# Identity products in the waits of the norms, one opening adaLN set, an earlier root table and a gate applied at eviction

## What was changed

Four things. The four opening adaLN blocks become one set with one accumulation, one eviction, one turn and one modulation of four members; the first pair of FFN weights is loaded between the second and third of them, and GpSimd's further adaLN loads wait for the fourth. TensorE multiplies the identity by itself, into a bank that nobody reads then, at five places in the norms (6, 10, 3 after each of seven sums, 5 and 13 times at 512 tokens, half of that at 256; the first norm has none). A root of a constant is taken within each down, so that ScalarE's root table is loaded there. The gate is multiplied in as ScalarE evicts the sublayer's output, in two halves (latent and context have gates of their own), and VectorE's gated additions become one plain addition. Instructions of `norm_in`, `sum_squares`, `post_tile`, `post_norm`, `first_block` and the loads of `gate_up` are touched.

```diff
--- before.py
+++ after.py
@@ -28,12 +28,13 @@
 ADA_ORDER = ([(0, b) for b in (0, 2, 1, 3)] + [(0, b) for b in range(4, 2 * N_MOD)] + [(1, b) for b in range(2 * N_MOD)])
 FIRST_BLOCKS = 4
 BESIDE = {(0, 0): (4, 16), (0, 1): (16, 27), (1, 0): (27, 36)}
-ADA_SETS = [[o] for o in range(FIRST_BLOCKS)]
+ADA_SETS = [list(range(FIRST_BLOCKS))]
 for _a, _b in sorted(BESIDE.values()):
     ADA_SETS += [list(range(o, min(o + 4, _b))) for o in range(_a, _b, 4)]
 SET_OF = {o: n for n, members in enumerate(ADA_SETS) for o in members}
 SILU_AT, SILU_STEP = 6, 8
 SUMMED = 8
+WARM = (6, 10, 3, 5, 13)
 LATE_FROM = 2 * SUMMED + 1
 SUM_TILE = FT - 4
 EPS = 1e-6
@@ -170,6 +171,7 @@
         vec2 = [own(f"vec2_{la}", [P, N_VEC2]) for la in range(DEPTH)]
         silu_c = own("silu_c", [P, SILU_AT + SILU_STEP * (KT - 1) + 32])
         eps_col = own("eps_col", [P, 1])
+        eps_root = own("eps_root", [P, 1])
         assert cursor[0] <= nc.sbuf_top, (cursor[0], nc.sbuf_top)
 
 
@@ -400,7 +402,15 @@
             sp.dma_start(rows_x[:, 0:2, :], x.rearrange("a (t p) d -> p (a t) d", p=P)).then_inc(x_loaded, 16)
             sp.dma_start(rows_x[:, 2:4, :], ctx_in.rearrange("a (t p) d -> p (a t) d", p=P)).then_inc(x_loaded, 16)
 
+            def pair_loads(src, s, at):
+
+                for w in range(2):
+                    sp.dma_start(raw[s][:, w * DM:(w + 1) * DM].rearrange("p (k c) -> p k c", k=KT), src[w][:, :, at:at + P])\
+                        .then_inc(raw_loaded[s], 16)
+
             for o in range(FIRST_BLOCKS):
+                if o == FIRST_BLOCKS // 2:
+                    pair_loads([w[0].rearrange("(k p) f -> p k f", p=P) for w in ffn_w[0][0:2]], 0, 0)
                 b = ADA_ORDER[o][1]
                 sp.dma_start(ada_first[o][:], ada_w[0].rearrange("(k p) f -> p k f", p=P)[:, :, b * BLOCK:(b + 1) * BLOCK])\
                     .then_inc(first_loaded[o], 16)
@@ -413,9 +423,8 @@
                     for j in range(2):
                         s, k = (n0 + j) % 2, (n0 + j) // 2 + i
                         wait(sp, lo_ready[s], k)
-                        for w in range(2):
-                            sp.dma_start(raw[s][:, w * DM:(w + 1) * DM].rearrange("p (k c) -> p k c", k=KT),
-                                         src[w][:, :, bass.ds(i * (2 * P) + j * P, P)]).then_inc(raw_loaded[s], 16)
+                        if n0 + 2 * i + j > 0:
+                            pair_loads(src, s, i * (2 * P) + j * P)
                 steps(sp, FT // 2, body)
 
             def down(layer, q):
@@ -628,6 +637,7 @@
             pool.wait_ge(eps_ready, 3)
             nc.gpsimd.memset(add_pick[:, 7:8], 1.0).then_inc(ones_ready, 1)
             vectors()
+            pool.wait_ge(first_loaded[FIRST_BLOCKS - 1], 16)
             ada_run(BESIDE[0, 0])
             mixer_constants(0)
             gla(0)
@@ -656,7 +666,7 @@
             def ada_row_out(o):
 
                 if o < FIRST_BLOCKS:
-                    act.wait_ge(ada_summed, SET_OF[o] + 1)
+                    act.wait_ge(ada_summed, FIRST_BLOCKS)
                 elif summed(o):
                     act.wait_ge(ada_added, pairs_before(o + 1))
                 else:
@@ -679,8 +689,7 @@
                 mean_root(T, norm["sq_used"], norm["rms_ready"], KT * z + KT)
                 if z == 0:
                     vectors()
-                    for o in range(FIRST_BLOCKS):
-                        ada_row_out(o)
+                    ada_row_out(0)
                 for k in range(KT):
                     act.wait_ge(norm["scaled"], KT * z + k + 1)
                     for st in range(T // LAT):
@@ -714,7 +723,13 @@
                 if t >= 2:
                     act.wait_ge(post["ysq_added"], (KT - 1) * z + t - 1)
                 nc.scalar.activation(tmp_a[b][:, 0:T], bank[4 + b][:, 0:T], ACT.Square).then_inc(post["ysq_ready"], 1)
-                nc.scalar.activation(dst[:, t, 0:T], bank[4 + b][:, 0:T], ACT.Copy).then_inc(post["y_ready"], 1)
+                if t == 0:
+                    act.wait_ge(mod_done, MODS_BEFORE_POST[z])
+                for st in range(T // LAT):
+                    cols = slice(st * LAT, (st + 1) * LAT)
+                    ins = nc.scalar.activation(dst[:, t, cols], bank[4 + b][:, cols], ACT.Copy,
+                                               scale=mod[z // 3][:, 3 * (z % 3) + 2, t, st:st + 1])
+                ins.then_inc(post["y_ready"], 1)
 
             def down(layer, q, z, T):
                 n0 = first_unit[f"dn{q}", layer]
@@ -726,6 +741,8 @@
                             ahead_of(split_hi, act, n0, i, 4, ahead)
                         if i == 0 and t == 1 and (layer, q) in BESIDE:
                             ada_row_out(BESIDE[layer, q][1] - 1)
+                        if i == 1 and t == 0:
+                            nc.scalar.activation(eps_root[:], eps_col[:], ACT.Sqrt)
                         unit_done(act, n0, i, 4, 2 * t + 1)
                         post_tile(Y_ffn, z, 2 * i + t, t, T)
                 steps(act, KT // 2, body)
@@ -975,8 +992,7 @@
                 if z == 0:
                     mod_tables()
                     split_lo(dve, 0)
-                    for o in range(FIRST_BLOCKS):
-                        modulation(o)
+                    modulation(0)
                 dve.wait_ge(mod_done, MODS_BEFORE[z])
                 dve.wait_ge(norm["rstd_spread"], z + 1)
 
@@ -1076,12 +1092,7 @@
                     if k + 1 < KT:
                         scale(k + 1)
                     dve.wait_ge(post["y_scaled"], KT * z + k + 1)
-                    for st in range(T // LAT):
-                        cols = slice(st * LAT, (st + 1) * LAT)
-                        ins = nc.vector.scalar_tensor_tensor(H[:, k, cols], tmp_b[k % 2][:, cols],
-                                                             mod[layer][:, 3 * q + 2, k, st:st + 1], H[:, k, cols],
-                                                             ALU.mult, ALU.add)
-                    ins.then_inc(post["h_added"], 1)
+                    nc.vector.tensor_tensor(H[:, k, 0:T], H[:, k, 0:T], tmp_b[k % 2][:, 0:T], ALU.add).then_inc(post["h_added"], 1)
 
             def down(layer, q, z, T):
                 n0 = first_unit[f"dn{q}", layer]
@@ -1584,11 +1595,10 @@
             def first_block(o):
 
                 pe.wait_ge(first_loaded[o], 16)
-                wait(pe, ada_rows, SET_OF[o])
                 for k in range(KT):
-                    lane, c0 = 32 * (k % 4), SILU_AT + SILU_STEP * k
+                    lane, c0 = 32 * (k % 4), SILU_AT + SILU_STEP * k - 2 * o
                     last = nc.tensor.matmul(ada_acc[lane:lane + 32, :], silu_c[:, c0:c0 + 32], ada_first[o][:, k, :],
-                                            start=(k < 4), stop=(k >= 4))
+                                            start=(o == 0 and k < 4), stop=(o == FIRST_BLOCKS - 1 and k >= 4))
                 last.then_inc(ada_summed, 1)
 
             def turn_block(o):
@@ -1616,12 +1626,26 @@
                                            rstd[0:32 * T // P, 0:P], start=True, stop=True)
                 return ins
 
+            def keep_warm(n, T):
+
+                for _ in range(n * T // TOK):
+                    nc.tensor.matmul(bank[6][:, 0:P], ident[:], ident[:], start=True, stop=True)
+
             def norm_in(z, T):
+
+                if z > 0:
+                    keep_warm(WARM[1], T)
                 for k in range(KT):
                     pe.wait_ge(norm["sq_ready"], KT * z + k + 1)
                     token_sums(tmp_a[k % 2], T, k == 0, k == KT - 1).then_inc(norm["sq_used"], 1)
+                    if z > 0 and k < KT - 1:
+                        keep_warm(WARM[2], T)
+                if z > 0:
+                    keep_warm(WARM[3], T)
                 pe.wait_ge(norm["rstd_ready"], z + 1)
                 spread_rows(T).then_inc(norm["rstd_spread"], 1)
+                if z > 0:
+                    keep_warm(WARM[4], T)
 
             def late(layer, q, unit):
 
@@ -1662,6 +1686,7 @@
                 token_sums(sq_sum, T, True, False)
                 pe.wait_ge(post["ysq_ready"], KT * z + KT)
                 token_sums(tmp_a[(KT - 1) % 2], T, False, True).then_inc(post["ss_done"], 1)
+                keep_warm(WARM[0], T)
                 pe.wait_ge(post["ss_rstd"], z + 1)
                 spread_rows(T).then_inc(post["ss_spread"], 1)
 
@@ -1985,11 +2010,9 @@
                     at = (2 * v + la) * P
                     nc.tensor.transpose(bank[4][:, at:at + P], rows_v[2 * la + v][:], ident[:]).then_inc(rows_turned, 1)
             pe.wait_ge(pick_ready, 1)
-            first_block(0)
-            for o in range(1, FIRST_BLOCKS):
+            for o in range(FIRST_BLOCKS):
                 first_block(o)
-                turn_block(o - 1)
-            turn_block(FIRST_BLOCKS - 1)
+            turn_block(0)
             for layer in range(DEPTH):
                 m, z = mixer, 3 * layer
                 if layer > 0:
```

## The program it belongs to

```python
def rms_norm(x, g):
    y = x * lax.rsqrt(jnp.mean(x * x, axis=-1, keepdims=True) + EPS)
    return y * g
def modulate(x, g, shift, scale):
    return rms_norm(x, g) * (1.0 + scale) + shift
def adaln_params(cvec, w, b):
    m = jax.nn.silu(cvec) @ w + b              # 1024 -> 9 * 1024
    return m.reshape(m.shape[:-1] + (N_MOD, D_MODEL))
def swiglu(u, wg, wu, wd):                     # 1024 -> 2816 -> 1024
    return (jax.nn.silu(u @ wg) * (u @ wu)) @ wd
def ffn_sublayer(x, shift, scale, gate, g_pre, g_post, wg, wu, wd):
    y = swiglu(modulate(x, g_pre, shift, scale), wg, wu, wd)
    return x + FFN_RES * gate * rms_norm(y, g_post)
# per layer: h = ffn_sublayer(h, ...); the same for the context
#   y = token_mixing(modulate(h, ...), modulate(hc, ...)) ; h = h + gate * rms_norm(y, g)
#   h = ffn_sublayer(h, ...)
```

## The kernel as it stood

| what | before |
|---|---|
| time, median of 3 runs | 2025.83 us (2021.49 to 2034.34) |
| profiled execution: its time, its span | 2030.69 us, 2028.9 us |
| busy share of the span: TensorE, VectorE, ScalarE | 92%, 55%, 37% |
| mean granted TensorE clock over the span | 0.951 |
| granted clock, 448 to 470 us (post norm and norm before the first mixer) | 0.51 |
| granted clock, 470 to 482 us (products after it) | 1.00 |
| TensorE waits for squares of the norm (L678), in all | 40.5 us |
| TensorE waits for the reciprocal (L968), in all | 24.1 us |
| TensorE waits for the first u_lo tiles (L985), in all | 19.7 us |
| TensorE waits for evictions of the first adaLN rows (L666) | 13.2 us |

### Its profile

One profiled execution on the slowest core, in us unless ns is written; L12 is line 12 of the kernel. 1 busy time (PEld: TensorE's weight loads), 2 busy tenths in 40 slices (PEclk: granted clock), 3 DMA queues, 4 the chain that ended last, 5 costly groups with the idle time before them and its releaser, 6 DMA issues. The chain is left out here.

```text
span 2028.9 us, 25722 instructions
## 1 busy us (share of the span) xinstructions
PE 1875.6 (92%) x10485; PEld 1523.8 (75%) x10485; DVE 1115.8 (55%) x1662; ACT 753.1 (37%) x1099; POOL 243.6 (12%) x327
## 2 busy tenths in 40 slices
PE   4899999978998886999999969999999699879997
PEld 2688877866786664878778848887887488769997
DVE  0677732245756646877532267775222676855544
ACT  3523222236435435222222252223222645654443
POOL 4011111011631000111010001110000152000000
PEclk7999999988999897999999979999999799979999
DMA  8366655342322022665653316665234243036653
GB/s 294 104 183 191 181 159 156 99 106 56 83 51 62 11 63 63 176 197 173 180 163 98 112 44 193 181 191 162 77 95 113 63 104 83 13 104 166 187 163 108
DMA packets 366469, 254.05 MB, mean 125 GB/s; under 512 B 30610, under 2 KB 343276, under 8 KB 366352
## 3 DMA queue, kind: packets, MB, share of 16 engines
q1 hardware_dynamic: 345648, 182.97, 32.7%
q0 software_dynamic: 20704, 69.44, 10.7%
HBM read 251.30 MB, written 1.07 MB: 124 GB/s over the span
## 5 line engine op out<-in xcount | busy, mean ns | idle before, releaser
L323 PE MATMUL bank<-u_hi,w_hi 128*128 128x512 f32 (+2 forms) x1872 | 690.5, 369 | 28.2 <-DVE u_lo L985 19.7
L324 PE MATMUL bank<-u_lo,w_hi 128*128 128x512 f32 (+2 forms) x1872 | 682.3, 364 | 0.0
L325 PE MATMUL bank<-u_hi,w_lo 128*128 128x512 f32 (+2 forms) x1872 | 681.5, 364 | 0.0
L307 DVE TENSOR_TENSOR w_lo<-raw,w_hi 128x2048 fp32r<-128x2048 f32 (+2 forms) x182 | 372.9, 2049 | 268.2 <-ACT w_hi L299 268.0
L323 PEld LDWEIGHTS bank<-u_hi,w_hi 128*128 128x128 f32 (+1 forms) x1872 | 357.3, 191 | 109.5 <-issue 49.8
L325 PEld LDWEIGHTS bank<-u_hi,w_lo 128*128 128x128 f32 (+1 forms) x1872 | 357.1, 191 | 57.0 <-issue 0.9
L324 PEld LDWEIGHTS bank<-u_lo,w_hi 128*128 128x128 f32 (+1 forms) x1872 | 357.6, 191 | 53.2 <-issue 0.5
L299 ACT ACTIVATE w_hi<-raw 128x2048 fp32r<-128x2048 f32 (+2 forms) x182 | 311.5, 1711 | 157.4 <-PE bank L325 135.9
L323 PE MATMUL bank<-ht_hi,w_hi 128*128 128x512 f32 (+1 forms) x704 | 256.6, 365 | 3.6 <-DVE w_lo L307 3.6
L325 PE MATMUL bank<-ht_hi,w_lo 128*128 128x512 f32 (+1 forms) x704 | 255.3, 363 | 0.0
L324 PE MATMUL bank<-ht_lo,w_hi 128*128 128x512 f32 (+1 forms) x704 | 255.3, 363 | 0.0
(11 more groups left out here) (242 smaller groups left out, 1492.6 us busy)
## 6 DMA issues: line engine op xcount, KB each, us to landing
ada_slot<-in_ada_w_dram POOLq DMA_DIRECT2D x128, 512.0 KB, 4.6
raw<-in_ffn_wg_dram SPq DMA_DIRECT2D x88, 512.0 KB, 4.8
raw<-in_ffn_wu_dram SPq DMA_DIRECT2D x88, 512.0 KB, 6.2
raw<-in_ffn_wd_dram SPq DMA_DIRECT2D x64, 384.0 KB, 3.4
raw<-in_ffn_wd_dram SPq DMA_DIRECT2D x64, 320.0 KB, 4.0
raw<-in_w_in_dram SPq DMA_DIRECT2D x32, 512.0 KB, 4.1
ada_first<-in_ada_w_dram SPq DMA_DIRECT2D x4, 2048.0 KB, 20.9
raw<-in_w_in_dram SPq DMA_DIRECT2D x16, 256.0 KB, 4.3
```

The costliest lines, as they stand in the source:

```text
L307: nc.vector.tensor_tensor(w_lo[s][:, 0:size], raw[s][:, 0:size], w_hi[s][:, 0:size].bitcast(F32), ALU.subtract).then_inc(lo_ready[s], 1)
L323: nc.tensor.matmul(acc, wh, xh, start=first, stop=False)
L324: nc.tensor.matmul(acc, wh, xl, start=False, stop=False)
L325: return nc.tensor.matmul(acc, wl, xh, start=False, stop=last)
```

## Expected

The prediction took TensorE, busy 92% of the span, to bound the kernel. Its terms of 13, 4.5, 3.5 and 5 us summed to 26 us, so 2000 us, range 1991 to 2012, with 0.74 for faster by over 1%.

## Timing with the edit

Change in run time: -0.76%.

The changed kernel takes 2011.95 us (median of 11 runs, 2006.96 to 2022.02) against 2027.3 us (11 runs of the kernel before); the ratio is 0.9924, 95% interval 0.9904 to 0.9944. It is 15.35 us faster, 0.8%. The profiled execution took 2006.96 us, the shortest of the 11; its span is 2004.9 us.

What follows compares the result with a forecast made beforehand.

Steps and rivals of the forecast that it cites:

- Opening: Start of the kernel: first norm applied at 42 to 44 us instead of 56.84, a gain of 13 us.
- Root table: Between sums and root in four downs: the 1.28 us load goes, about 1.1 us each, 4.5 us gained.
- Gate: Post norms: one plain add replaces two gated adds; 0.9 us net in each of four, 3.5 us gained.
- Filler: Spread before the FFN or projection: about 1.1 us warm instead of 2.08, in five norms, 5 us gained.
- The slow first products: First unit after a norm: no gain, since TensorE again waits 0.30 us for VectorE's u_lo by its end.
- The way to slower: Norms: identity products at half speed cost 5 us each, opening stays transfer-bound; 2035 us; chance of slower 0.03.

## Afterwards

### Why the prediction was right in direction and too large

The main cause of the measured gain of 15.35 us (2027.3 to 2011.95) is the opening: with the opening alone the kernel took 2011.44 us, 15.3 below the kernel before. Early root table and gate save about another 11 us by the traces, and the filler (the identity products in the norms) takes 5 to 8 of it back by standing in front of the last sums of each norm. The prediction was 26 us faster, 2000 us, within 1991 to 2012, most likely faster by over 1%. The direction held, but the gain is below 1%, and the time lies inside the range by 0.05 us, which is luck (a second set of runs gave 2006.3). What failed is the filler: it was put at 5 us gained and cost 5 to 8 us in the traces outside of the first mixing stage. The other parts came at about their size or above it.

- *Opening, 13 us, the norm applied at 42 to 44 us instead of 56.84.* Held, in part by luck. It was applied at 42.06. The last block was expected at about 36, with its products at the low clock (3.64 us); it was there at 37.09, and the products took 1.92. In the six other traces with this opening they took 2.36 to 3.64 and the norm was applied at 43.23 to 44.93, 12 to 14 us earlier than before. Nothing of it was lost later: without the first mixing stage, from that point to the end of the span it took 1656.8 us with the opening alone and 1657.0 before. What of it the one set is worth and what the earlier weight pair, no run tells.
- *Root table, loaded within each down instead of between sums and root, 4.5 us.* Held. The opening with the early table took 2006.08, 5.4 us below the opening alone (2011.44), with intervals that overlap a little; in the traces the four downs together are 4.9 us shorter. The Trainium skill ("ScalarE: Activation LUTs", What ACT_TABLE_LOAD costs) gives about 1283 ns for the load and about 1380 ns more of draining at each switch. The trace agrees with the first, 1.28 us; the second doesn't show here, as before the change the root started 1.30 us after the load's start (441.47 to 442.77).
- *Gate, less what filler ahead of the sums costs, 3.5 us.* The gate's own gain held, the queue was sized too low. A plain addition takes 0.69 us for the pair's 0.87 (0.64 was expected). From the root of the post norm to that of the next norm it took 16.0 to 16.9 us with opening and table alone and 15.1 to 15.6 with the gate added and no filler: about 1 us in each of four norms, as the earlier additions let ScalarE's split begin earlier. With filler the step takes 16.5 us, in one norm 18.0, so gate and queue together lost about 2 us instead of gaining 3.5.
- *Filler, 5 us from faster spreads.* The effect was there and the net was not. The clock holds in most norms, and the spread (the product that puts the reciprocal on all partitions) takes 1.16 us instead of 2.08. But the sums of the last four tiles come bunched after the split of 1.91 us, with squares in two buffers: a square waits for the sum two before it, and each sum waited for 0.94 us of filler in TensorE's queue. They started 1.22 us apart, 4.1 us for four, where without filler four took 2.6 us at half clock (440.99 to 443.63). A full clock does not help a sum that stands in a queue behind filler. With the filler taken out from between these four sums alone the root came 1.6 to 2.9 us earlier in each of the four norms.
- *The slow first products gain nothing.* Supported: with slow first products and no filler at all, the second FFN of the first layer and the first of the second took only about 0.9 us more from root to root than with filler, which is the spread's difference (2.08 less 1.16), as VectorE's u_lo sets the pace of the first unit (its tiles follow about 1.65 us apart with filler too).
- *The way to slower, 5 us lost in each norm at half clock.* It happened in a small form: in the norm at 1548 to 1566 us the clock fell about the 1.84 us wait for the split (0.81 granted from 1557 to 1566), and filler of 0.94 us took up to 1.65. It cost 1.5 us more there, in one norm of four.

Taken together, the trace parts give 13.8 + 6.3 + 4.6 - 6.1, about 18.6 us outside of the first mixing stage, against 15.35 us by the medians; the 3 us between them are within what medians of this kernel move (the changed kernel gave 2011.95 in one set of runs and 2006.3 in another). With all filler out the kernel took 2002.31 and, in a second set, 2008.08 us, with ratio intervals of 0.986 to 0.9904 and 0.9869 to 0.9923 against 0.9904 to 0.9944 for the whole change, so the filler's loss rests on the traces rather than on the times. The first mixing stage is left out of this: it took 308 to 311 us in all three traces with filler and in one of five without, 315 to 319 in the others, and whether filler has a part in that stays open.

### What to carry to other kernels

Work that only holds a clock belongs where the engine has nothing queued behind it until its end; between operations that another engine hands over in a bunch, 0.94 us of it each time set them 1.22 us apart, where they came about 0.6 to 0.7 apart without it. Count idle time that filler covers as no gain by itself: here the filler took 50 us of waits off TensorE's list, and outside of the first mixing stage the path got longer. And look first at the in-order queue of each engine at the start of a kernel: a wait for a late load in front of a short eviction, and four rounds in turn behind it, were worth more than all the clock.

### What the runs showed of the hardware that was not expected

- The same norm, the one before the second layer's mixer, lost the clock in both traces of the changed kernel (18.03 and 18.04 us from root to root, 16.5 in the three others), with the same wait of 1.84 us in all four of them. The wait alone doesn't decide it.
- The mean granted clock is a poor guide to the time: 0.955 without filler and 0.987 with it gave spans of 2004.8 and 2004.9 us, and outside of the first mixing stage the second took 6 us longer. In the norms of the first, at half clock, TensorE still waited 36.2 us in all for squares.
- An eviction with a gate as its scale, in two halves of 256 columns, took 0.83 us from PSUM, where one plain eviction of 512 took 0.59.
